# A hybrid attention and mixture-of-experts layer on one core: the scale and shift of the first gathered tokens move between two VectorE passes, and TensorE's waits are filled with unread products

## The diff under test

On VectorE, the second pass over `acc` now comes behind `take_xe` of the first block. On TensorE, the wait for the block table `blocks` moves from ahead of the first `select` to ahead of the expert loop, and the products that nobody reads (`keep_clock`, into bank 3) are 17 in place of 12 before `members`, and 3, 2 and 5 new ones stand in the waits behind them.

```diff
@@ VectorE
             dve.wait_ge(rows_landed, 16 * 5)
-            for t in range(TILES):
+            def gain_rows_of(t):
                 dve.wait_ge(zhat_ready, 2 * t + 2)
                 v.scalar_tensor_tensor(out=acc[:, t, :], in0=acc[:, t, :], scalar=small[:, 32 + 2 * t:33 + 2 * t], in1=ln_g_row,
                                        op0=ALU.subtract, op1=ALU.mult).then_inc(gained, 1)
+
+            gain_rows_of(0)
...
             take_xe(1, 1)
+            gain_rows_of(1)
 
             dve.wait_ge(gained, TILES)
@@ TensorE
-            keep_clock(3, 12)
+            keep_clock(3, 17)
             pe.wait_ge(members, 1)
...
             p.matmul(ps[0:EXPERTS, 6, 0:1], mem[:, 1, :], ones[:, 0:1], start=False, stop=True).then_inc(ranks, 1)
+            keep_clock(3, 3)
             pe.wait_ge(block_cnt, 1)
...
-            pe.wait_ge(blocks_ready, 1)
             pe.wait_ge(fold_ready, 1)
             pe.wait_ge(zhat_ready, 2 * TILES)
...
             select()
+            keep_clock(3, 2)
             pe.wait_ge(xg_ready, 1)
             turn_selected()
+            keep_clock(3, 5)
...
+            pe.wait_ge(blocks_ready, 1)
             for e in range(EXPERTS - 1):
```

## The program it belongs to

```python
x = layer_norm(ALPHA * x + jnp.matmul(mixed, w_out[l]), ln1_g[l], ln1_b[l])
ffn = hier_moe(x, ...)                    # 4 groups of 8 experts, each 2048 -> 512 -> 2048
x = layer_norm(ALPHA * x + ffn, ln2_g[l], ln2_b[l])

# hier_moe: the group by the largest of 4 logits, in it the 2 largest of 8 experts
gate = one_hot(group) * sum(one_hot(top2) * weight)         # (256, 4, 8)
for gi in range(N_GROUPS):
    h = silu(einsum('td,edf->tef', xt, w_gate[gi])) * einsum('td,edf->tef', xt, w_up[gi])
    y = y + einsum('tef,efd->td', h * gate[:, gi, :, None], w_down[gi])
```

## Where the time went without the edit

| | |
|---|---|
| time, median of 3 runs | 1313.13 us (1310.98 to 1315.4) |
| time of the profiled execution | 1312.98 us |
| its span in the profile | 1311.3 us |
| mean granted TensorE clock | 0.918 |
| TensorE products busy | 1092.1 us (83%) |
| VectorE busy | 581.1 us (44%) |
| ScalarE busy | 311.8 us (24%) |
| GpSimd busy | 168.0 us (13%) |
| data moved | 471.43 MB, mean 360 GB/s |
| chain of waits, by engine | DMA 48%, PE 48%, ACT 2%, DVE 2%, issue 1% |

### Its profile

One profiled execution on the slowest core, in us unless ns is written; L12 is line 12 of the kernel. 1 busy time (PEld: TensorE's weight loads), 2 busy tenths in 40 slices (PEclk: granted clock), 3 DMA queues, 4 the chain that ended last, 5 costly groups with the idle time before them and its releaser, 6 DMA issues.

```text
span 1311.3 us, 21523 instructions
## 1 busy us (share of the span) xinstructions
PE 1092.1 (83%) x8236; PEld 600.2 (46%) x8236; DVE 581.1 (44%) x820; ACT 311.8 (24%) x529; POOL 168.0 (13%) x391
## 2 busy tenths in 40 slices
PE   9999999999989776679877976797677776768986
PEld 8998889778844222223322432242222322223442
DVE  6544555665365243224433543252233424224565
ACT  5433476884151000001100100110000000001122
POOL 3000023331021010001100111010000101000110
PEclk9999999999989799888987999898888879888998
DMA  9755554547789999999999999999999999998796
GB/s 348 213 190 193 178 167 164 195 144 268 314 358 427 428 427 428 427 429 427 427 427 428 427 427 428 428 426 430 425 428 428 427 428 427 428 426 360 318 426 286
DMA packets 64299, 471.43 MB, mean 360 GB/s; under 512 B 9445, under 2 KB 9541, under 8 KB 39265
## 3 DMA queue, kind: packets, MB, share of 16 engines
q1 hardware_dynamic: 62432, 464.42, 86.4%
q0 software_dynamic: 1232, 4.31, 0.9%
q10 hardware_dynamic: 560, 1.59, 0.4%
HBM read 467.78 MB, written 2.41 MB: 359 GB/s over the span
## 4 chain that ended last, share of the span: by engine, by line
DMA 48%; PE 48%; ACT 2%; DVE 2%; issue 1%; ACTq 0%; POOL 0%; DVEq 0%; POOLq 0%
DMA ring<-in_w_up 29%; DMA ring<-in_w_gate 18%; PE ps L1640 10%; PE ps L1343 8%; PE ps L1345 7%; PE ps L1344 7%; PE ps L1651 4%; PE ps L1600 2%; PE ps L1630 2%; PE ps L1623 1%; PE ps L1388 1%; PE ps L1396 1%; PE ps L1606 1%; PE ps L1414 1%; PE ps L1506 0%
## 5 line engine op out<-in xcount | busy, mean ns | idle before, releaser
L1640 PE MATMUL ps<-ring,reg_q 128*32 128x512 f32 x2144 | 320.5, 734 | 176.5 <-DMA ring<-in_w_up 88.2
L1640 PEld LDWEIGHTS ps<-ring,reg_q 128*32 128x32 f32 x2144 | 76.8, 122 | 400.6 <-issue 241.0
L1212 DVE COPY reg_q<-ps 128x512 f32<-128x512 f32 x36 | 38.0, 1055 | 470.8 <-PE ps L1640 470.8
L978 DVE TENSOR_TENSOR ring_r<-ring,ring_r 128x2048 fp32r<-128x2048 f32 x50 | 114.8, 2309 | 40.8 <-ACT ring_r L764 40.5
L1343 PE MATMUL ps<-reg_t_r,ring_r 128*128 128x256 f32 x416 | 120.7, 290 | 0.8 <-DVE ring_r L1050 0.6
L1344 PE MATMUL ps<-reg_x_r,ring_r 128*128 128x256 f32 x416 | 117.5, 283 | 0.0
L1345 PE MATMUL ps<-reg_t_r,ring_r 128*128 128x256 f32 x416 | 117.5, 283 | 0.0
L1651 PE MATMUL ps<-ring,work 128*32 128x512 f32 x1008 | 115.8, 595 | 1.1
L764 ACT CAST ring_r<-ring 128x2048 fp32r<-128x2048 f32 x50 | 94.2, 1902 | 28.3 <-DMA ring<-in_w_in 28.3
L682 POOL COPY pick_gate<-work 128x2 f32 x36 | 6.7, 187 | 695.4 <-PE ps L1686 693.8
L906 ACT COPY reg_q<-ps 128x512 f32<-128x512 f32 x36 | 37.7, 1048 | 215.6 <-PE ps L1640 215.6
(11 more groups left out here) (272 smaller groups left out, 1409.9 us busy)
## 6 DMA issues: line engine op xcount, KB each, us to landing
ring<-in_w_gate SPq DMA_DIRECT2D x64, 2048.0 KB, 37.3
ring<-in_w_down SPq DMA_DIRECT2D x54, 2048.0 KB, 40.5
ring<-in_w_up SPq DMA_DIRECT2D x53, 2048.0 KB, 40.3
ring<-in_w_in SPq DMA_DIRECT2D x35, 1024.0 KB, 5.2
reg_v<-in_w_up SPq DMA_DIRECT2D x11, 2048.0 KB, 40.2
reg_v<-in_w_down SPq DMA_DIRECT2D x10, 2048.0 KB, 41.9
ring<-in_w_out SPq DMA_DIRECT2D x16, 1024.0 KB, 5.1
reg_v<-ext_dram POOLq DMA_DIRECT2D x8, 512.0 KB, 6.2
```

The lines of the kernel that those rows point to most:

```text
L978: v.tensor_tensor(lo_part(i), raw_part(i), hi_part(i).bitcast(f32), ALU.subtract).then_inc(part_split, 1)
L1212: v.tensor_copy(gu_turned[:, 1], ps[:, 1, :].rearrange("p (m c) -> p m c", c=FC)).then_inc(up_sb, 1)
L1640: ins = p.matmul(ps[q * BLOCK:(q + 1) * BLOCK, m, :], xeT[:, 2 * h + c, q * BLOCK:(q + 1) * BLOCK], w[:, c * 4 + q, :], start=h == 0 and c ...
```

## Forecast, written ahead of the run

The prediction took the kernel to be bound by the weight stream from about 384 us, its restart set by the tenth half's issue. Its terms summed to +0.6 to +2.0 us, likeliest +0.8, giving 1313.9 us, range 1310.8 to 1317.2 us.

## Measured

The edit hardly moved the run time (+0.24%).

The changed kernel takes 1317.43 us (median of 16 runs, 1314.09 to 1318.87); the kernel before, run beside it, takes 1313.72 us (16 runs, 1310.88 to 1315.89). The ratio is 1.0024, 95% interval 1.0015 to 1.0032: slower by 2.0 to 4.2 us. The profiled execution took 1318.29 us, its span is 1316.6 us, against 1312.98 and 1311.3 us before.

The account below looks back on a forecast made before the run.

Parts of the forecast that it names:

- The end follows the restart of the stream, and TensorE's gain ends in the ring: Weight stream: tenth half's issue sets the end; TensorE's first two experts finish early, then wait for the third's weights.
- The strongest way to the other side: End follows TensorE, 1.8 us earlier at take_xe and 1.8 us more in first gate products: 1309.6 us.
- The unread products hold the clock: TensorE's gather and turning: if the clock, 0.65 then 0.50 before, is held, they shorten by up to 1.4 us.
- The second pass ends about 7.0 us behind the table's cast: VectorE: second pass ends behind take_xe at about 377.4 us (378.8 if the clock stays low), not 375.2.
- the tenth half leaves 3.6 us behind the second pass: SyncE: eight small loads take 3.6 us after the second pass, freeing it at about 381.1 us (382.5).
- that sum: Whole kernel: gains and delays together give +0.6 to +2.0 us, likeliest +0.8.
- Within 0.3%: Whole kernel: time stays within 0.3% of the kernel before, chance 0.87.

## Afterwards

### Why the prediction was right in its mechanism and too small in its size

**The main cause.** The second residual pass on VectorE is not only VectorE's own work. SyncE waits for it before it may issue eight small loads and, behind them in the same program, the tenth half of the expert weights, which restarts a stream that then bounds the kernel for 800 us. Moving the pass behind the scale and shift of the first tokens delayed that half. The order alone, put into the kernel before, took 1317.36 us against 1313.7 us (ratio 1.0020, interval 1.0011 to 1.0029); the changed kernel with only the order put back took 1313.88 us.

The Trainium skill, "DMA: Bandwidth & Descriptors", section "Anatomy of one DMA — SWDGE (gpsimd) path", says that a DMA's wait for a semaphore happens on the sequencer that issues it. The trace agrees: SyncE stood 16.7 us at this one wait (13.4 us before) with the weights queued up in its program behind it, and with the wait and the small loads moved three halves down the tenth half left 6.88 us behind the start of the block table's cast and not 12.39 us, and the kernel took 1314.39 us.

**"The end follows the restart of the stream, and TensorE's gain ends in the ring": right.** TensorE did get its gain at the start: the first expert's products began 4.89 us behind the block table, not 6.45 us, and its 64 gate and up products took 7.43 us and not 9.72 us. The earlier start did not reach the end. The strongest way to the other side, an end that follows the first expert's start and 1309.6 us, fell: with the order put back the first expert starts 1.2 us later behind the table, and the kernel is 3.5 us faster. What the faster gather did bring is a second pass that ends 7.10 us behind the table, where with only the order changed it ended 9.00 us behind it. A later table (0.95 us) and slower small loads (0.83 us), both told below, took about as much back, so that the two kernels take the same 1317.4 us.

**"The unread products hold the clock": right.** The granted clock was 1.00 from 370 to 385 us, where in the kernel before it was 0.70, 0.50 and 0.77 in the same three stretches; the gather took 1.92 us and not 2.62 us. No gain in the time can be measured from it: with those products, the earlier gather and the old VectorE order together the ratio was 0.9995 (0.9985 to 1.0004).

**"The second pass ends about 7.0 us behind the table's cast" (377.4 against 370.42 us): right.** It ended 7.10 us behind it.

**The step that failed: the tenth half leaves 3.6 us behind the second pass.** The prediction counted only the issue of the eight small loads. The way measured 5.29 us in the changed kernel, and 4.46 us where only the order was changed: between the last small load and the tenth half SyncE needs another 0.86 us, the same in four of the profiles. In the trace before this could not be read directly. There the tenth half waited for TensorE's first read of gate weights, so the gap of 1.82 us behind the last small load was put down wholly to that wait, with no time of SyncE's own in it. The remaining 0.83 us are the last four small loads, which took 2.64 us to issue and in other runs 1.81 us; why isn't shown. With these two lengths the forecast comes out at what the profile shows. By its own terms, with the clock held, SyncE is free at 377.4 + 3.57 = 380.97 us (it wrote 381.1 us), 0.40 us behind the 380.57 us of before. The way is longer by 5.29 - 3.57 = 1.72 us and the pass ended 0.12 us later than said, and 0.40 + 1.72 + 0.12 = 2.24 us, the loss measured between the table and the tenth half.

**A step left out: the longer row of unread products.** The prediction priced the new ones nowhere. The 34 matrix instructions of the 17 products took 5.67 us, the 24 of the 12 before took 2.92 us. At the pace of the trace before, 34 would take about 4.1 us (an estimate: 34 x 2.92 / 24) and be over before the memberships; the granted clock was 0.66 here and not 1.00. So they held back the products that rank the tokens, which wait behind them on TensorE, and made the table 0.95 us later. With 12 in place of 17 the kernel took 1316.73 us, 0.7 us less than 1317.43, which is within the intervals: a small term at most, and not the cause.

**The number.** 1313.9 us was forecast with a range up to 1317.2 us; 1317.43 us was measured, 0.2 us above it. The forecast started from 1313.13 us for the kernel before, which measured 1313.72 us beside the changed one, so the fair comparison is the difference: +0.8 us was forecast out of +0.6 to +2.0 us, and the medians differ by 3.7 us, nearly twice the upper end of that sum. Of these the profile shows 2.24 us between the table and the tenth half and 0.95 us ahead of the table; the 0.5 us that are left are within the intervals. "Within 0.3%" is what came by the ratio of 1.0024, though its interval reaches 1.0032.

### What to carry to other kernels

Before an operation is moved back on one engine, list every semaphore wait on it, on the issuing queue above all: the engine that gains from the new order may have slack while the queue behind the moved operation has none. Where loads share one issuer, put those that restart a full stream ahead of small ones that are needed only at the end; here that gave back 3.0 of the 3.7 us. And the gap in front of an issue that has two conditions holds the issuer's own time as well; take its length from a place where nothing else is waited for.

### What the runs showed of the hardware that had not been expected

- Unread products meant to keep the clock up ran partly at the lower clock level themselves. 24 of them took 2.92 us in the two profiles with the old TensorE program (granted clock 1.00 from 365 to 370 us), and 4.55 us with the new one and the same count of 12 products ahead of the memberships (0.66 in the same stretch). TensorE's work up to them is the same in both programs, and what moved the low stretch isn't shown.
- SyncE took 0.86 us between its last small load and the next issue with nothing left to wait for (a register load and two waits that were already met stand between them), and four small loads of 64 KB each took 1.72 to 2.64 us to issue.
- A delay of 4.79 us in one 2 MB load was found again as 4.85 us after 800 us of a stream at 427 GB/s.
- The same 32 products near the end took 3.64 us in the three profiles of 1312 to 1313 us and 5.20 to 5.29 us in the three of 1317 to 1318 us, at a granted clock of 1.00 in the first three and 0.69 to 0.78 in the others from 1287.5 to 1293 us. What decides it isn't shown.
